# Hymba layer on one core: bias table, QK squares, FFN-input squares and late norms moved; VectorE adds the FFN-input squares in the third and fourth input projection

**Profile.** One profiled execution on the slowest core, in us unless ns is written; L12 is line 12 of the kernel. 1 busy time (PEld: TensorE's weight loads), 2 busy tenths in 40 slices (PEclk: granted clock), 3 DMA queues, 4 the chain that ended last, 5 costly groups with the idle time before them and its releaser, 6 DMA issues.

```text
span 2103.0 us, 26117 instructions
## 1 busy us (share of the span) xinstructions
PE 2021.3 (96%) x9546; PEld 1668.9 (79%) x9546; DVE 1370.8 (65%) x1920; ACT 900.2 (43%) x1460; POOL 412.5 (20%) x510
## 2 busy tenths in 40 slices
PE   8898999999899999999999979999999999999798
PEld 6686787877688888888888867788888888888677
DVE  4586665767586565655888654966565566986663
ACT  4384663747433333333433443533333333334432
POOL 4444536645510000000000210000000000001310
PEclk9999999999999999999999989999999999999899
DMA  7656666463943323225724128532322328251143
GB/s 183 193 176 226 205 202 221 159 240 122 319 140 106 110 65 95 81 70 179 287 70 150 41 51 220 155 111 65 93 82 70 106 92 306 93 180 41 43 128 100
DMA packets 197034, 293.27 MB, mean 139 GB/s; under 512 B 16299, under 2 KB 117588, under 8 KB 195628
## 3 DMA queue, kind: packets, MB, share of 16 engines
q1 hardware_dynamic: 171520, 211.92, 33.0%
q0 software_dynamic: 22976, 79.19, 11.0%
q10 hardware_dynamic: 2412, 0.50, 0.1%
HBM read 224.43 MB, written 68.69 MB: 139 GB/s over the span
## 4 chain that ended last, share of the span: by engine, by line
PE 82%; DVE 6%; DMA 3%; POOL 3%; issue 3%; ACT 2%; SPq 0%; ACTq 0%; POOLq 0%; DVEq 0%
PE bank L2592 13%; PE bank L2594 13%; PE bank L2596 13%; PE bank L2629 7%; PE bank L2630 7%; PE bank L2631 7%; PE bank L2292 3%; PE bank L2293 3%; PE bank L2294 3%; PE bank L2268 2%; PE bank L2270 2%; PE bank L2269 2%; POOL acc L816 1%; DMA w_parts<-w_split 1%; DVE stage L1571 1%
## 5 line engine op out<-in xcount | busy, mean ns | idle before, releaser
L2592 PE MATMUL bank<-a_hi,ring_hi 128*128 128x512 f32 x1232 | 479.8, 389 | 2.8 <-issue 2.1
L2596 PE MATMUL bank<-a_hi,ring_lo 128*128 128x512 f32 x1232 | 479.3, 389 | 0.0
L2594 PE MATMUL bank<-a_lo,ring_hi 128*128 128x512 f32 x1232 | 479.3, 389 | 0.0
L2592 PEld LDWEIGHTS bank<-a_hi,ring_hi 128*128 128x128 f32 x1232 | 231.3, 188 | 52.2 <-issue 2.8
L2596 PEld LDWEIGHTS bank<-a_hi,ring_lo 128*128 128x128 f32 x1232 | 231.3, 188 | 47.8
L2594 PEld LDWEIGHTS bank<-a_lo,ring_hi 128*128 128x128 f32 x1232 | 231.3, 188 | 47.8
L2629 PE MATMUL bank<-d_hi 128*128 128x512 f32 x616 | 239.8, 389 | 0.0
L2631 PE MATMUL bank<-d_hi,d_lo 128*128 128x512 f32 x616 | 239.7, 389 | 0.0
L2630 PE MATMUL bank<-d_lo,d_hi 128*128 128x512 f32 x616 | 239.6, 389 | 0.0
L1383 ACT ACTIVATE d_hi<-keep 128x1024 fp32r<-128x1024 f32 x132 | 139.8, 1061 | 201.9 <-PE bank L2631 184.8
L2005 DVE TENSOR_TENSOR d_lo<-keep,d_hi 128x1024 fp32r<-128x1024 f32 x132 | 163.9, 1244 | 53.0 <-ACT d_hi L1383 52.9
(11 more groups left out here) (259 smaller groups left out, 3903.2 us busy)
## 6 DMA issues: line engine op xcount, KB each, us to landing
w_parts<-w_split POOLq DMA_DIRECT2D x88, 512.0 KB, 5.0
hidden_T<-hid POOLq DMA_DIRECT2D x88, 256.0 KB, 2.3
raws<-in_w_gate SPq DMA_DIRECT2D x80, 256.0 KB, 4.6
raws<-in_w_up SPq DMA_DIRECT2D x80, 256.0 KB, 5.1
keep<-hidden_T SPq DMA_DIRECT2D x66, 256.0 KB, 3.6
raw<-in_w_ple_gate SPq DMA_DIRECT2D x64, 256.0 KB, 4.2
keep<-in_w_down SPq DMA_DIRECT2D x44, 256.0 KB, 4.1
other<-hidden_T SPq DMA_DIRECT2D x44, 256.0 KB, 7.2
```

The costliest lines, as they stand in the source:

```text
L2592: mm(dst[:, :], wh[:, g, cols], a_hi[o][:, k, :], start=fresh and k == 0, stop=False, skip_group_check=True)
L2594: mm(dst[:, :], wh[:, g, cols], a_lo[o][:, k, :], start=False, stop=False, skip_group_check=True)
L2596: ins = mm(dst[:, :], wl[:, g, cols], a_hi[o][:, k, :], start=False, stop=k == 3, skip_group_check=True)
```

**Timings so far.**

| | us |
|---|---|
| median of 3 runs (lowest, highest) | 2104.95 (2103.85, 2105.86) |
| the profiled execution, its own time | 2105.09 |
| its span, first to last instruction | 2103.0 |
| TensorE busy in the span | 2021.3 (96%) |
| VectorE, ScalarE, GpSimd busy | 1370.8, 900.2, 412.5 |
| mean granted TensorE clock | 0.988 |

**Reference program.**

```python
hn = rmsnorm(h, g_attn_norm)
z = hn @ w_in                       # q 512, k 128, v 128, u 512 columns
q, k = rmsnorm per head of 64       # "QK norm"
a = sliding_window_sink_attention(q, k, v, sinks, rel_bias)   # blocks of 128, window 128
m = multiscale_pool_mixer(u, w_pool, pool_scale)
h = h + concat(a, m) @ w_out
hn = rmsnorm(h, g_ffn_norm)         # "the FFN's input"
h = h + (silu(hn @ w_gate) * (hn @ w_up)) @ w_down
gate = sigmoid(rmsnorm(h, g_ple_norm) @ w_ple_gate)
h = h + gate * (p @ w_ple_proj)     # "PLE"
```

**Change tried.** It moves work between halves, and moves seven adds in each of z(2) and z(3) from GpSimd to VectorE. No matmul is added or taken away.

- z(0): `store_band` to half 7, ahead of `powers`; `spread_band` to half 10; `load_bias` to half 13. VectorE's wait for the bias moves to its first softmax.
- QK norm of tiles 1 and 2: squares to halves 15 to 18 of z(1) and z(2), means and powers to halves 16 to 19.
- z(2), z(3): ScalarE's squares of the FFN's input at halves 0 (two), 1, 2, 3, 4 (one each) and 5 (two); VectorE adds them at the end of the same half.
- Last tile of the FFN's input: all eight squares behind FFN beats 0 to 3, two a beat, in slots and an accumulator of their own, which lie where the sixth a operand goes later; TensorE turns the sum after product (4, 0) instead of (1, 0); VectorE's reduction goes from beat 4 to beat 5.
- PLE, g = 0 and 2: squares 0 to 3 of the second tile ahead of the first tile's spread; squares 4 to 7 behind `split(ple + 2)`; the normalising of its chunk pairs 2 and 3 from e = 0, r = 3 to e = 1, r = 1 and 2.

```diff
-SQUARES2_AT = {0: (0, 1), 1: (2, 3), 2: (4, 5), 3: (6, 7)}
+SQUARES2_AT = {0: (0, 1), 1: (2,), 2: (3,), 3: (4,), 4: (5,), 5: (6, 7)}
-SQUARES2_OF_LAST_AT = {8: 0, 9: 1, 10: 2, 11: 3}
-QK_SQUARES_AT = {0: {12: 0, 13: 1, 14: 2, 15: 3}, 3: {12: 0, 13: 1, 14: 2, 15: 3}}
+QK_SQUARES_AT = {1: {15: 0, 16: 1, 17: 2, 18: 3}, 2: {15: 0, 16: 1, 17: 2, 18: 3}, 0: {12: 0, 13: 1, 14: 2, 15: 3}, 3: {12: 0, 13: 1, 14: 2, 15: 3}}
+QK_MEAN_AT = {1: {16: 0, 17: 1, 18: 2, 19: 3}, 2: {16: 0, 17: 1, 18: 2, 19: 3}, ...
+QK_POWERS_AT = {1: {16: 0, 17: 1, 18: 2, 19: 3}, 2: {16: 0, 17: 1, 18: 2, 19: 3}, ...
+        sq_last = sb("sq_last", [P, 2, T], WIDE)
+        acc_last = sb("acc_last", [P, T], WIDE + 4)
@@ GpSimd, z_section and out_section
                         if half == 7:
+                            store_band()
                             powers(NORM1[0])
-                    if t == 0 and half == 8:
-                        store_band()
-                    if t == 0 and half == 11:
+                    if t == 0 and half == 10:
                         spread_band()
-                    if t == 0 and half == 18:
+                    if t == 0 and half == 13:
                         load_bias()
                     if t >= 2:
-                        for k in SQUARES2_AT.get(half, ()):
-                            if k:
-                                add_squares(NORM2[t - 2], k, sq, acc)
                     if t < 2:
-                        if half < 4:
-                            squares_qk(t + 1, half)
-                        if 1 <= half < 5:
-                            powers_qk(t + 1, half - 1)
-                        if SQUARES2_OF_LAST_AT.get(half, 0):
-                            add_squares(NORM2[3], SQUARES2_OF_LAST_AT[half], sq, acc)
@@ GpSimd, ffn_section, half 0
-                    for k in range(4, KC):
-                        add_squares(NORM2[3], k, sq, acc)
+                    for k in range(1, KC):
+                        add_squares(NORM2[3], k, sq_last, acc_last)
                     powers(NORM2[3])
@@ ScalarE, out_section, a_part_hi and ffn_beat
-                        if half in SQUARES2_OF_LAST_AT:
-                            k = SQUARES2_OF_LAST_AT[half]
-                            act.wait_ge(out_added, 24 + k + 1)
-                            square(NORM2[3], k, h_last[:, k, :], sq)
                 elif o == 6:
                     act.wait_ge(a_sum, 5 * half + 5)
+                    if half == 0:
+                        act.wait_ge(acc_T, NORM2[3] + 1)
-                    else:
-                        act.wait_ge(acc_T, NORM2[3] + 1)
@@ ScalarE, ffn_section
-                        if c == 0 and half == 0 and o == 0:
-                            for k in range(4, KC):
+                        ffn_beat(half, c, o)
+                        if c == 0 and half == 0 and o < 4:
+                            if o == 0:
+                                act.wait_ge(panel_used, ROW_PANELS)
+                            for k in (2 * o, 2 * o + 1):
                                 act.wait_ge(out_added, 24 + k + 1)
-                                square(NORM2[3], k, h_last[:, k, :], sq)
-                        ffn_beat(half, c, o)
+                                square(NORM2[3], k, h_last[:, k, :], sq_last)
@@ ScalarE, down_section (end) and ple_section
+                for j in range(4):
+                    square_late(g + 1, j)
                 spread(NORM3[g], bank[BS1[3]], spread3)
...
-                else:
-                    for j in range(KC):
+                split(ple + 2)
+                if not second:
+                    for j in range(4, KC):
                         square_late(g + 1, j)
-                split(ple + 2)
-                            if r == 3:
-                                norm3_hi(g + 1, 2)
-                                norm3_hi(g + 1, 3)
+                        if not second and e == 1 and r == 1:
+                            norm3_hi(g + 1, 2)
+                            norm3_hi(g + 1, 3)
@@ VectorE
+            def add_squares(n, j):
+                dve.wait_ge(sq_done, 8 * n + j + 1)
+                if j > 1:
+                    dve.wait_ge(acc_done, 7 * n + j - 1)
+                else:
+                    dve.wait_ge(acc_T, n)
+                nc.vector.tensor_tensor(acc[:, :], sq[:, 0, :] if j == 1 else acc[:, :], sq[:, j % 2, :],
+                                        ALU.add).then_inc(acc_done, 1)
+                if s == 0 and k == 0:
+                    dve.wait_ge(bias_landed, 32)
-                if t == 0:
-                    dve.wait_ge(bias_landed, 32)
+                    if t >= 2:
+                        for k in SQUARES2_AT.get(half, ()):
+                            if k:
+                                add_squares(NORM2[t - 2], k)
-                else:
-                    dve.wait_ge(acc_done, 7 * NORM2[3] + 7)
-                        if c == 0 and half == 0 and o == 4:
+                        if c == 0 and half == 0 and o == 5:
                             sum_squares(NORM2[3], bank[6])
-                        if 1 <= half < 5:
-                            qk_mean(t + 1, half - 1)
@@ TensorE, ffn_section
-                            if half == 0 and c == 0 and (o, g) == (1, 0):
-                                turn_squares(NORM2[3], acc, bank[6])
-                            if half == 0 and c == 0 and (o, g) == (6, 0):
+                            if half == 0 and c == 0 and (o, g) == (4, 0):
+                                turn_squares(NORM2[3], acc_last, bank[6])
+                            if half == 0 and c == 0 and (o, g) == (6, 1):
                                 turn_rstd(NORM2[3], bank[7])
```

More of the change, by code:

```diff
@@ L75 @@
 SCALE2_LAST_AT = {5: (0, 1), 6: (2,), 7: (3,)}
-SQUARES2_OF_LAST_AT = {8: 0, 9: 1, 10: 2, 11: 3}
-QK_SQUARES_AT = {0: {12: 0, 13: 1, 14: 2, 15: 3}, 3: {12: 0, 13: 1, 14: 2, 15: 3}}
-QK_MEAN_AT = {0: {14: 0, 15: 1, 16: 2, 19: 3}, 3: {13: 0, 14: 1, 15: 2, 16: 3}}
-QK_POWERS_AT = {0: {14: 0, 15: 1, 16: 2, 19: 3}, 3: {13: 0, 14: 1, 15: 2, 16: 3}}
+QK_SQUARES_AT = {1: {15: 0, 16: 1, 17: 2, 18: 3}, 2: {15: 0, 16: 1, 17: 2, 18: 3}, 0: {12: 0, 13: 1, 14: 2, 15: 3}, 3: {12: 0, 13: 1, 14: 2, 15: 3}}
+QK_MEAN_AT = {1: {16: 0, 17: 1, 18: 2, 19: 3}, 2: {16: 0, 17: 1, 18: 2, 19: 3}, 0: {14: 0, 15: 1, 16: 2, 19: 3}, 3: {13: 0, 14: 1, 15: 2, 16: 3}}
+QK_POWERS_AT = {1: {16: 0, 17: 1, 18: 2, 19: 3}, 2: {16: 0, 17: 1, 18: 2, 19: 3}, 0: {14: 0, 15: 1, 16: 2, 19: 3}, 3: {13: 0, 14: 1, 15: 2, 16: 3}}
 QK0_AT = {("z", 1): 1, ("o", 0): 9, ("o", 1): 9, ("z", 3): 18}
@@ L2154, in ple_section @@
                             if r == 3:
-                                normalise3(g + 1, 2)
                                 norm3_lo(g + 1, 1)
-                                normalise3(g + 1, 3)
-                                norm3_lo(g + 1, 2)
-                                norm3_lo(g + 1, 3)
+                        if not second and e == 1 and r == 1:
+                            normalise3(g + 1, 2)
+                            normalise3(g + 1, 3)
+                        if not second and e == 1 and r == 2:
+                            norm3_lo(g + 1, 2)
+                            norm3_lo(g + 1, 3)
                         if g == 1 and e == 0 and r >= 2:
```

**Estimate beforehand.** TensorE was taken as the bound, busy 2021.3 of 2103.0 us, leaving some 80 us of idle time plus clock loss. Gains of 2.9 + 7.6 + 1.4 + 1.0 + 15.1 = 28.0 us gave 2077.0 us, range 2063 to 2091.

**Effect.** Run time went down by 0.67%.

The changed kernel takes 2092.03 us (median of 5 runs, 2083.22 to 2096.05) against 2104.95 before. The ratio is 0.9933, with a 95% interval of 0.9905 to 0.9961: some 14 us faster, where 28 were forecast. The profiled execution has a span of 2089.9 us, 13.1 less than that of before.

What follows compares the result with a forecast made beforehand.

Steps and rivals of the forecast that it cites:

- z(0), bias: Start of z(1): the 8.6 us bias stall goes, a new 5.2 us stall comes near 67 us; gain 2.9 us.
- QK norm: Out(0): waits for `h` and `qkn` and their clock loss go, 10.2, less 2.6 paid in z(1) and z(2); gain 7.6.
- adds on VectorE: z(2), z(3): the 1.93 us stall at 386.17 goes, one add in fourteen gets through at about 0.5; gain 1.4 us.
- last tile: FFN start: the 5.5 us `w_parts` stall and clock go, 7.5, against 6.5 of waits at products 4 and 6; gain 1.0.
- PLE: PLE g = 0 and 2: stall falls from 11.43 to 5.5 us, the 1.93 us one goes; gain 15.1 over both halves.
- 0.5 more for the low parts: z(0): allowance of 0.5 us for low parts that come late after VectorE's `w_lo` behind the bias wait.
- an add beyond 3 us: FFN start: GpSimd's adds should be near 1.3 us; one beyond 3 us would mean a wrong term.
- the PLE stall stays: PLE: `copy_proj` waits for `w_lo` or the first normalising slips, so 5.9 × 2 is not won; 2089 us, chance 0.10.
- FFN adds starve: FFN start: adds wait for VectorE's runs and the sum turns late; 9 us worse, 2086 us, chance 0.16.
- slower: FFN start: GpSimd's seven adds take 12.20 us each and stop TensorE at (4, 0) for 60 us; 2137 us, chance 0.03.
- FFN adds are free: FFN start: VectorE's instructions go on beside GpSimd's adds; 6.5 us less, 2070.5 us, chance 0.12.
- the spread lands early: z(0): the spread takes 7.6 us, lands at 55, and the bias costs nothing; 8 us less, 2069 us, chance 0.12.

Runs made afterwards that it cites:

- again: The changed kernel measured once more, unedited: 2091.08 us, ratio 0.9933 to the kernel before.
- qk_undone: Changed kernel with the QK norm of tiles 1 and 2 put back in out(0) and out(1): 2088.04 us.
- qk_norm_early: Changed kernel with VectorE's qk_normalise of block 0 at half 5 of out(0) and out(1) instead of 8: 2085.80 us.
- adds_gpsimd: Changed kernel with the seven adds a section of z(2) and z(3) back on GpSimd, at the same halves: 2081.17 us.
- adds_end_earlier: Changed kernel with the squares in z(2) and z(3) ending one half earlier, VectorE still adding them: 2088.06 us.
- last_adds_tiny: Changed kernel with adds 2 to 7 of the last tile's FFN norm taking 8 of 512 columns, for timing only: 2085.05 us.
- combined: Changed kernel with bias transfers back at 8, 11, 18, z(2)/z(3) adds on GpSimd, qk_normalise at half 5, and PLE's copy_proj ahead of squares 4 to 7: 2062.08 us.
- last_undone: Changed kernel with the move of the last tile's FFN norm taken back: 2090.87 us.
- bias_load_later: Changed kernel with load_bias at half 16 of GpSimd's list instead of 13, spread_band left in place: 2088.22 us.

**Why the prediction was right, and where it was wrong.**

The direction was right, and the ratio of 0.9933 answers to 2090.9 us, at the very upper end of the range of 2063 to 2091; the central figure of 2077 was 14 us too low. That the time lies inside is partly luck: executions of this kernel spread over 10 us and more, and the plain median of 2092.03 lies outside. What held is the mechanism of PLE, of z(0) and of the last tile; two of the five terms, the QK norm and the adds, came out with the wrong sign in these executions. The terms against the traces (the two profiled executions, at the common places named above):

| term | forecast | traces |
|---|---|---|
| z(0), bias | 2.9 | 1.5 |
| QK norm | 7.6 | −2.0 |
| adds on VectorE | 1.4 | −5.7 |
| last tile | 1.0 | 1.9 |
| PLE | 15.1 | 18.7 |
| not assigned | | −1.3 |
| sum | 28.0 | 13.1 |

- **z(0).** Right in every link. 5.2 us were forecast, 5.7 came (5.3 to 6.9 in the other profiles with these transfers). "0.5 more for the low parts" was 1.80 us at 86.69. Missed: SyncE's panel load slowed by the earlier spread (11.4 us instead of 4.5), which held TensorE for 3.0 us once the first cause was gone.
- **QK norm.** This is a step that failed: "They go: 6.9 + 0.8, and 2.5 of clock". The `h` stalls went (6.9 and 2.5 of clock), but `qkn` did not; it rose from 0.75 to 2.33 us, since `qk_normalise` kept its place and TensorE now came to it 5 us sooner. With its clock that is 1.6 + 1.5. The longer wait on `w_parts` at 235.34 and the clock behind it cost 1.1 + 1.5 more; that the move caused these two is not shown, for in `again` the same wait was 1.69 us without a drop. The means' price was low as well: 1.64 us more at 163.39 and 0.71 at 172.66, then 0.96 and 1.31 around the start of out(1), 4.6 in all against 2.6, in which 1 us was for the port. Another 1.1 on `w_parts` came in out(1), where 1.5 on `h` had gone. qk_undone and qk_norm_early show both sides of it.
- **Adds on VectorE.** The step that failed most, and with the wrong sign: "SQUARES2 end two halves later, at 5; the sum is turned at 6, one half behind". A half of TensorE is not a half of VectorE. Its last adds came out 2.56 us after TensorE asked, twice, behind waits of its attention step, and the second one took 1.6 us of clock; 1.1 of the 1.93 us at the scores of z(3) was won (0.87 is left). The bound for exactly this was 1 us each without the clock. adds_gpsimd shows the loss and adds_end_earlier that it is VectorE's load and order, not that one half. The rival on the slower side was looked for at the FFN; it had its place here.
- **Last tile.** Place and mechanism right: stalls at products 4 and 6. They were 2.24 and 2.08 instead of 3 to 4 us, with 1.1 of clock between them: 5.4 in all against 6.5. GpSimd's adds were not near 1.3 us each, though: the six behind the first took 1.38 to 3.16. By the forecast's own sign (an add beyond 3 us) that is a wrong part of the term, but no add waited longer than for one VectorE instruction, and the sum was not late.
- **PLE.** Right: 5.5 us forecast, 5.16 and 5.19 measured, ended by `proj`, and both stalls of 1.9 and 1.7 gone. (The recorded steps, 1223 + 2 × 1.4 + 0.6 + one bank, add up to 1226.9 and not 1227.4, which would have been a stall of 5.0.) The term was small by 3.6. I took 0.5 off for the adds beside the normalising, which cost nothing that shows, and let the clock loss stay whole, where the matmuls behind the stall lost 0.6 and 0.9 us less than before. Part of the rest is the one execution: `again` has the same stalls, but 2.4 us less of a gain in PLE, with the clock behind them at 0.50 and 0.55 where it was 0.66 and 0.61.
- **The clock.** Missed as well: a wait of 2.3 us was counted as 2.3 us. Four such waits were followed by slower matmuls, some 6 us in the profiled execution; behind one of them, at 603.40, this cost no time in the end.
- **The rivals.** The nearest number, 2089, belonged to *the PLE stall stays*, and it is refuted: both stalls fell from 11.43 to 5.2 us. *FFN adds starve* and *slower* are, too, by adds of at most 3.16 us; *FFN adds are free* by last_adds_tiny; *the spread lands early* by its 13.5 us.

Open: the 1.3 us not assigned; and whether the transfers' early places would be harmless if the panel's load were issued ahead of the spread, which was not tried.

**What to carry to other kernels.**

Work that is moved to an engine with time to spare is still done in that engine's order: look at what its list waits for just ahead of the new place, not at its busy share or at its time per instruction, since here VectorE, which takes half as long for an add, delivered the sum later. When a stall is to be removed, go on to the next instruction that each producer owes, for the stall was also the slack of that one; moving it up with the rest turned a move worth nothing into one worth some 5 us. And take an edit of several parts apart: here one line of the bias edit held the gain, and the rest of it only cost.

**What the runs showed of the hardware that was not expected.**

- **The clock behind short stalls.** Over the 14 profiles (before, after and the twelve above), by the length of TensorE's idle time and the mean clock of the 5 us behind it: none of 128 stalls of 0.9 to 1.5 us was followed by the lower level, 2 of 64 of 1.5 to 2.0 us, 3 of 13 of 2.0 to 2.2, 16 of 19 of 2.2 to 2.4, 14 of 23 of 2.4 to 2.7, and 3 of 3 of 2.7 to 4. It is not the length alone: the ten of 2.0 to 2.2 us that kept 1.00 are all the same stall, at product 6 of the FFN start, and the three elsewhere were all followed by the lower level; the turn at 260.57 kept 1.00 and the one at 399.15 had 0.66, both behind 2.56 us, and the 2.25 us stall at the FFN start was followed by 0.66 in ten profiles and by 1.00 in the combined kernel's. A mean of 0.66 over 5 us is a time at 1.2 GHz and the rest at 2.4.
- **GpSimd's adds and VectorE's two-input subtracts shut each other out.** 3.38 against 2.29 us for the same 2048 elements, 2.30 against 1.22 for 1024. An add beside them took up to 3.16 us in the changed kernel, and 12.20 beside five in a row in before and in last_undone, where the five kept their 2.28.
- **A large transfer from GpSimd's queue delays a weight panel.** The spread of 1.5 MB took 13.0 to 14.7 us. The second transfer of a panel load of SyncE, 256 KB, issued 3.5 us behind it took 11.0 to 12.1 us, and 4.5 to 5.2 when it was issued 0.4 us ahead; in bias_load_later TensorE waited 2.96 us for it.
